# Reordered ends of two hybrid mixers, with four additions per mixer on GpSimd in place of VectorE

**Profiler page.** The page is one execution under the profiler, slowest core; times in us unless marked ns, Lnnn a source line. Parts: engine busy times, 40 slices in busy tenths (PEclk is TensorE's granted clock), DMA queues, the critical chain, the costliest instruction groups (busy, mean ns, idle before and its releaser), DMA issues.

```text
span 1430.7 us, 20354 instructions
## 1 busy us (share of the span) xinstructions
PE 1376.3 (96%) x8145; PEld 1209.2 (85%) x8145; DVE 1015.4 (71%) x1019; ACT 780.7 (55%) x790; POOL 77.8 (5%) x93
## 2 busy tenths in 40 slices
PE   5998999999999999999999999999999999999996
PEld 5996999998987879999989888788888888888874
DVE  4888654566447786455564477878888888888887
ACT  4664444444555444444445554436777767667763
POOL 2000000000000000000000000039000000000000
PEclk9999999999999999999999999989999999999998
DMA  9544666674454356666744443469999999999991
GB/s 266 164 148 119 176 181 193 184 235 127 153 172 146 112 176 178 190 190 177 236 147 141 162 156 102 162 239 324 373 362 347 333 359 362 346 343 381 354 315 63
DMA packets 238851, 317.99 MB, mean 222 GB/s; under 512 B 10544, under 2 KB 141744, under 8 KB 238640
## 3 DMA queue, kind: packets, MB, share of 16 engines
q1 hardware_dynamic: 234048, 300.52, 63.4%
q0 software_dynamic: 4720, 16.32, 4.0%
HBM read 314.70 MB, written 2.10 MB: 221 GB/s over the span
## 4 chain that ended last, share of the span: by engine, by line
PE 83%; DVE 8%; ACT 5%; issue 1%; DMA 1%; POOL 0%; SPq 0%; DVEq 0%; ACTq 0%
PE ps L1807 25%; PE ps L1809 24%; PE ps L1808 24%; DVE w_lo L1079 2%; ACT w_hi L619 1%; PE ps L2207 1%; PE ps L2226 1%; PE ps L2454 1%; DMA lg_all<-in_decay_bwd_dram 1%; DVE w_lo L1661 1%; PE ps L1848 1%; DMA raw<-in_w_in_dram 1%; PE ps L2393 1%; ACT scr L899 1%; PE ps L2242 1%
## 5 line engine op out<-in xcount | busy, mean ns | idle before, releaser
L1079 DVE TENSOR_TENSOR w_lo<-raw,w_hi 128x2048 fp32r<-128x2048 f32 x126 | 287.9, 2290 | 180.3 <-ACT w_hi L619 154.3
L619 ACT ACTIVATE w_hi<-raw 128x2048 fp32r<-128x2048 f32 x99 | 188.3, 1908 | 102.3 <-PE ps L1809 98.5
L1807 PE MATMUL ps<-xt_hi,w_hi 128*128 128x256 f32 x848 | 240.2, 283 | 0.0
L1808 PE MATMUL ps<-xt_lo,w_hi 128*128 128x256 f32 x848 | 240.0, 283 | 0.0
L1809 PE MATMUL ps<-xt_hi,w_lo 128*128 128x256 f32 x848 | 239.9, 283 | 0.0
L1661 DVE TENSOR_TENSOR w_lo<-raw,w_hi 128x2048 fp32r<-128x2048 f32 (+1 forms) x65 | 143.6, 2216 | 29.0 <-ACT w_hi L983 28.9
L1807 PEld LDWEIGHTS ps<-xt_hi,w_hi 128*128 128x128 f32 x848 | 162.6, 192 | 1.5 <-issue 0.7
L1808 PEld LDWEIGHTS ps<-xt_lo,w_hi 128*128 128x128 f32 x848 | 162.7, 192 | 0.9
L1809 PEld LDWEIGHTS ps<-xt_hi,w_lo 128*128 128x128 f32 x848 | 162.7, 192 | 0.0
L1807 PE MATMUL ps<-w_hi,xt_hi 128*128 128x512 f32 (+2 forms) x448 | 160.2, 358 | 1.5 <-DVE scr L1453 1.5
L1809 PE MATMUL ps<-w_hi,xt_lo 128*128 128x512 f32 (+2 forms) x448 | 156.6, 349 | 0.0
(11 more groups left out here) (440 smaller groups left out, 2651.0 us busy)
## 6 DMA issues: line engine op xcount, KB each, us to landing
raw<-in_moe_w_dram SPq DMA_DIRECT2D x144, 512.0 KB, 5.7
raw<-in_w_in_dram SPq DMA_DIRECT2D x99, 512.0 KB, 4.7
scr<-in_moe_w_dram SPq DMA_DIRECT2D x90, 512.0 KB, 7.1
raw<-in_ffn_w_dram SPq DMA_DIRECT2D x66, 512.0 KB, 4.8
scr<-in_moe_w_dram SPq DMA_DIRECT2D x54, 384.0 KB, 5.0
raw<-in_w_gate_dram SPq DMA_DIRECT2D x22, 512.0 KB, 4.0
raw<-in_w_up_dram SPq DMA_DIRECT2D x22, 512.0 KB, 5.2
raw<-in_w_down_dram SPq DMA_DIRECT2D x22, 512.0 KB, 4.4
```

Source lines behind the costliest of these rows:

```text
L619: A_(w_hi[:, slot, :], raw[:, slot, :], ACT.Copy).then_inc(hi_ready, 1)
L1079: TTo(w_lo[:, slot, :], raw[:, slot, :], w_hi[:, slot, :].bitcast(F32), ALU.subtract).then_inc(lo_ready, 1)
L1807: MM(dst, a_hi, b_hi, start=start, stop=False)
L1808: MM(dst, a_hi, b_lo, start=False, stop=False)
```

**Timings so far.**

| What | Value |
|---|---|
| Median of 3 runs | 1431.1 us |
| The profiled execution: time; span of its trace | 1432.59 us; 1430.7 us |
| Mean granted clock of TensorE | 0.991 |
| Busy: TensorE (PE), VectorE (DVE), ScalarE (ACT), GpSimd (POOL) | 96%, 71%, 55%, 5% |
| Chain that ended last, by engine | PE 83%, DVE 8%, ACT 5% |
| First mixer's end, 506 to 512 us: PE busy; DVE busy; granted clock | 3.70; 5.42; 0.89 |
| Second mixer's end, 901 to 907 us: PE busy; DVE busy; granted clock | 4.20; 4.75; 0.72 |
| First end: PE starts the far half, 501.56; first product of `out`, 517.39 | 15.83 us apart |
| Second end: PE starts the far half, 894.01; first product of `out`, 909.85 | 15.84 us apart |

**Computes.**

```python
def hybrid_mixer(h, w_in, b_gate, sink_logits, decay_fwd, decay_bwd, w_o_attn, w_o_ret, w_out):
    q_a, k_a, v_a, q_r, k_r, v_r, g_f, g_b, gate_logits = split_columns(h @ w_in, IN_SIZES)
    y_attn = windowed_gqa(q_a, k_a, v_a, sink_logits) @ w_o_attn          # (256 x 512) @ (512 x 1024)
    y_ret = bidirectional_retention(q_r, k_r, v_r, g_f, g_b, decay_fwd, decay_bwd) @ w_o_ret   # the same shapes
    gates = jax.nn.sigmoid(gate_logits + b_gate)
    merged = gates[..., :D_MODEL] * y_attn + gates[..., D_MODEL:] * y_ret
    return merged @ w_out                                                  # (256 x 1024) @ (1024 x 1024)

for layer in range(2):
    x = layer_norm(DEEPNORM_ALPHA * x + hybrid_mixer(x, ...), ln1_g[layer], ln1_b[layer])
    ffn = swiglu(x, ...) if layer == 0 else moe_swiglu(x, ...)   # 8 experts, top 2
    x = layer_norm(DEEPNORM_ALPHA * x + ffn, ln2_g[layer], ln2_b[layer])
```

**Patch.** Four additions per mixer (128x512 each), `merged = y_mix[0] + y_mix[1]`, leave VectorE's `yr` step and stand on GpSimd, with a semaphore `gated_first` for the first token tile. The lists of the three other engines are reordered: ScalarE and VectorE split unit 22 (`next 19`) ahead of `ret_t 1`, ScalarE splits unit 23 and 24 earlier too, VectorE does `yr 2` ahead of `merge 0`, and TensorE does `yr_near (1, 1)` between `merge 0` and `merge 1`.

```diff
-           ("yr_near", (1, 0)), ("yr_far", (1, 0)), ("merge", 0), ("merge", 1), ("yr_near", (1, 1)), ("merge", 2), ("yr_far", (1, 1)),
-           ("out", 0)]
-END2_ACT = [("ret_t", 1), ("next", 19), ("next", 20), ("merge", 0), ("merge", 1), ("next", 21), ("merge", 2), ("next", 22), ("out", 0)]
-END2_DVE = [("ya_out", 0), ("ret_t", 1), ("next", 19), ("ya_out", 1), ("next", 20), ("yr", 0), ("yr", 1), ("merge", 0), ("merge", 1),
-            ("yr", 2), ("merge", 2), ("next", 21), ("yr", 3), ("next", 22), ("out", 0), ("merge", 3)]
+           ("yr_near", (1, 0)), ("yr_far", (1, 0)), ("merge", 0), ("yr_near", (1, 1)), ("merge", 1), ("merge", 2),
+           ("yr_far", (1, 1)), ("out", 0)]
+END2_ACT = [("next", 19), ("next", 20), ("ret_t", 1), ("next", 21), ("merge", 0), ("merge", 1), ("merge", 2), ("next", 22),
+            ("out", 0)]
+END2_DVE = [("next", 19), ("ya_out", 0), ("ret_t", 1), ("ya_out", 1), ("next", 20), ("yr", 0), ("yr", 1), ("yr", 2), ("merge", 0),
+            ("merge", 1), ("merge", 2), ("next", 21), ("yr", 3), ("next", 22), ("out", 0), ("merge", 3)]
...
# GpSimd, after its loads of b_row
+                for i in range(4):
+                    n, t = i // 2, i % 2
+                    q, c = Q_MIX[l] + 21 + n, slice(n * 512, n * 512 + 512)
+                    wait_evacuated(pool, q - 2)
+                    if t:
+                        wait_evacuated(pool, q)
+                    else:
+                        pool.wait_ge(ev("gated_first"), 2 * l + n + 1)
+                    nc.gpsimd.tensor_tensor(merged[:, t, c], y_mix[:, 0, t, c], y_mix[:, 1, t, c], ALU.add).then_inc(ev("merged_rows"), 1)
...
# VectorE, step yr(i)
-                    if t:
-                        mixed.then_inc(evacuated[q % 2], 1)
-                        wait_evacuated(dve, q)
-                    else:
-                        link(mixed)
-                        wait_evacuated(dve, q - 2)
-                    TTo(merged[:, t, c], y_mix[:, 0, t, c], y_mix[:, 1, t, c], ALU.add).then_inc(ev("merged_rows"), 1)
+                    mixed.then_inc(evacuated[q % 2] if t else ev("gated_first"), 1)
```

**Predicted.** TensorE bounds nearly everywhere, VectorE the two mixer ends. The product with w_out begins 3.8 us earlier, less up to 2 us for the clock; kept twice, 3.6 to 7.6 us, taken as 6: 1425.3 us, range 1421 to 1430.5.

**Effect.** Change in run time: -0.38%.

With the change the kernel takes 1426.09 us (median of 6 runs, 1423.17 to 1428.05) against 1431.33 us before (6 runs), a ratio of 0.9962 with a 95% interval of 0.9948 to 0.9977: 5.2 us less. The forecast was 1425.3 us.

A forecast was written before the change was run, and what follows sets the result against it.

The forecast's parts named there:

- VectorE bounds the two ends, through its gatings and additions: Two mixer ends: VectorE works without a gap, TensorE waits 1.63 and 0.67 us for added rows, then runs slower.
- The time lost between the far half and the product with `w_out`: Between far half and product with w_out: TensorE is idle or slow for about 5.7 us before the change.
- The wait of VectorE for ScalarE is removed: VectorE in a mixer's end: the change removes its wait of 1.11 us for ScalarE.
- Three additions of 0.69 us are off VectorE's way: VectorE in a mixer's end: the change removes three additions of 0.69 us each from its way.
- a slope from small shapes: GpSimd's additions: from 0.23 us for 24 columns and 0.38 for 72, 512 columns estimated at some 1.5 us.
- The far half starts 1.2 us later: Start of the far half: splitting ahead of the gating delays it about 1.2 us, TensorE idle about 1.4 us.
- The third addition holds the third merge up by 0.5 us: Third merge: GpSimd's third addition delays it by perhaps 0.5 us.
- The fourth addition was taken to cost nothing: Mixer's end: the forecast gives delays for the first three additions' merges or none, and names no cost for the fourth.
- its way to slower: GpSimd's 512-column addition takes 4 us or more, each end loses some 3 us, 1437 us; slower by over 0.3%: 0.07.
- The clock might fall in the idle stretch before the far half: Before the far half: TensorE's idle 1.4 us may bring the lower clock, losing up to 2 us of the gain.
- The centre of 6 us for both ends: Whole kernel: gain expected from 3.6 to 7.6 us over two ends, taken as 6.
- The gain of an end is kept by what follows: After either end: feed-forward and experts hang on it, so the gain is kept twice, 3.6 to 7.6 us.

**Why the prediction was right, and where its steps were wrong.**

The main cause of the gain is the reordering of the lists, not the move of the additions. With the new order and the additions on VectorE the kernel took 1423.22 us against 1431.6 before (ratio 0.9943); with the additions on GpSimd and the old order 1435.86 us (ratio 1.0028). The full change, 1426.09 us against 1431.33, is a gain of 8.4 us from the order less some 3 us for the move; alone, the move cost 4.3 us. The length of an end is given below as the time from the transposes of the retention rows to the first product with the fourth tile of `w_out`: 26.68 us before, 23.67 with the change.

- **VectorE bounds the two ends, through its gatings and additions.** Right. Before, TensorE waited 1.63 and 0.67 us for added rows and then ran at the lower clock; with the change both waits and the slow stretch are gone. The time lost between the far half and the product with `w_out`, counted at 5.7 us, was 5.4: with the new order and the additions on VectorE, where TensorE waits for nothing in it, this part took 10.43 us instead of 15.83. The lower clock was some 1.4 us of it, an estimate: four transposes and the products up to the start of the sixth took 3.05 us in it, and 1.65 at full clock in a kernel that had the new order of the later steps alone.
- **The wait of VectorE for ScalarE is removed.** Right, and it is one half of the gain: splitting the weight tiles ahead of the retention rows, alone in the kernel before, took each end from 26.68 to 24.15 us (ratio 0.9964). The other half is the order of the later steps, with VectorE's third gating ahead of its merge steps: without the early splits it gave 24.16 us. The forecast walked the new lists but named no gain from this part. Both together give 22.44, a gain of 4.24 us, 0.8 less than the sum of the two. Each alone also does away with the stretch at the lower clock (1.00 granted at the merges with either), so its 1.4 us are counted twice in that sum. That would make 1.4 us, and not 0.8; the other 0.6 would be waits that go only with both parts, as TensorE still waited 1.51 us before the third merge with the early splits alone, and 1.65 us before the first with the later order alone. This is worked out from the rows and was not isolated. TensorE's own new list gave nothing where the additions are on VectorE: with its old list the end took 22.47 us.
- **Three additions of 0.69 us are off VectorE's way, which was counted as a gain.** Wrong step. VectorE has room for them in the new order (it idles 1.36 us before the third gating with the change), and GpSimd takes 1.31 us for one. With these three on GpSimd and the fourth back on VectorE, the product with `w_out` began 13.86 us after the retention rows' transposes, and 13.69 with all four on VectorE: moving the three cost 0.17 us of an end. By the Trainium skill, GPSIMD Engine Reference, section on performance versus the Vector engine, GpSimd needs 1.96 times as long for such an addition over 2048 columns; this trace agrees with 1.31 / 0.69 = 1.9 over 512. The forecast put it at 1.5 us by a slope from small shapes; that slope (0.23 us for 24 columns, 0.38 for 72) gives some 1.75.
- **The far half starts 1.2 us later.** Right: it started 2.10 us after the retention rows' transposes before and 3.25 after, with TensorE idle 1.27 us (1.4 forecast).
- **The third addition holds the third merge up by 0.5 us.** Too large: TensorE shows no gap there, and only its weight load waited, 0.19 us. The product with `w_out` began 4.07 us earlier by the distance, 3.8 forecast.
- **The fourth addition was taken to cost nothing.** Wrong, and this is the term missing from the sum. It took 3.20 us beside a split of VectorE, and 1.30 us when the split was moved ahead of it. ScalarE's split of the fourth tile of `w_out` waits for it, VectorE's for that, and TensorE waited 0.85 and 0.87 us: of the 4.07 us gained up to the first product with `w_out`, 1.06 were given back. With that one addition back on VectorE the wait was gone and the end 1.08 us shorter (22.59 against 23.67), 1423.96 us. The forecast had named a collision with VectorE's reads, but only as its way to slower.
- **The clock might fall in the idle stretch before the far half, for up to 2 us.** It did not: the granted clock stayed at 2.4 GHz in both ends. The centre of 6 us for both ends stood between 7.6 us with no such fall and 3.6 with one; the ends gave 6.0 us by the trace, but because 2.1 us went to the fourth addition. So the total is right partly by luck: the allowance for a fall of the clock that did not come made up for a loss that was not counted.
- **The gain of an end is kept by what follows.** Right: the retention rows' transposes of the second mixer came 3.25 us earlier (888.66 instead of 891.91 us), those of the first only 0.30 us (499.16 instead of 499.46), so 2.95 us of the first end's 3.01 were still there 390 us later.

**What to carry to other kernels.**

When an engine has idle time in front of a step that waits for another engine, put independent work into that hole before moving work to a slower engine: here the order alone gave 8.4 us, and the move took 3 us back. Before giving GpSimd an elementwise step, look at what VectorE does at that moment: beside an operation of VectorE with both inputs in SBUF, the addition here took 1.9 us longer, and 2.06 us of that operation were left when it started. Follow every step that is moved to the last thing that waits for it, here a weight split two engines further on, and not only to the one it was moved for.

**What the runs showed of the hardware that was not expected.**

An addition of 128x512 on GpSimd takes 1.25 to 1.31 us, and 3.20 us when VectorE starts a split (2.28 us, both inputs in SBUF) 0.22 us before it; it ended 1.14 us after the split did. So it was, within 0.01 us, in both ends of the full change and in both with the old order. With the split moved ahead of it the same addition took 1.30 us. VectorE's split was not slower for it (2.28 us). The Trainium skill, SBUF — State Buffer, section "SBUF: two separate sides", has this as a lock: a VectorE operation with two SBUF inputs and a GpSimd operation that reads SBUF share one port pair, and the one that starts later is held until the other is through. These runs agree with it: beside gatings, whose first input is in PSUM, the additions kept to 1.31 us. No addition here began ahead of such an operation of VectorE, so what it would do to VectorE is not shown.

The granted clock did not follow the length of one wait. After waits of 1.63 and then 0.67 us TensorE ran at 0.58 of full speed over 4 us; after a wait of 1.65 us, followed by two sets of transposes with six products between them before a second wait, of only 0.17 us, it stayed at full speed in both ends. So it did after the single wait of 1.51 us with the early splits alone, and after the 1.27 us before the far half with the change. After the longest wait, 2.33 us with the additions on GpSimd in the old order, the transposes right behind it took 0.89 us instead of 0.66, and from 512 to 514 us, behind a second wait of 0.34 us, the granted clock was 0.50. A single gap of 1.5 to 1.65 us is not enough to count on a slow stretch, in a forecast or in an expectation.
